# First group's GLU before the v projection, and the convolution's window copied from SBUF to SBUF

### What is the reference?

```python
def gmlp_spatial_gating(z, ln_g, ln_b, w_s, b_s):
    z = jax.nn.gelu(z)
    u, v = jnp.split(z, 2, axis=-1)
    v = layer_norm(v, ln_g, ln_b)
    ...   # w: w_s masked by chunks of 64 in blocks of 128 positions, 4 heads
    sg = jnp.einsum('hij,bnjhc->bnihc', w, vb) + b_s.T[None, None, :, :, None]
    return u * sg.reshape(bsz, s, A_WIDTH)

def conformer_conv_module(z, conv_w, conv_b, ln_g, ln_b):
    a, g = jnp.split(z, 2, axis=-1)
    h = a * jax.nn.sigmoid(g)
    h = lax.conv_general_dilated(h, ...) + conv_b    # causal, depthwise, 31 taps, 512 channels
    h = layer_norm(h, ln_g, ln_b)
    return jax.nn.silu(h)

def reference(x, ...):          # d = 1024, hidden width of the FFN 2816
    xn = rms_norm(x, norm1_g)
    z = jnp.einsum('bsd,de->bse', xn, w_in)                 # 1024 -> 2048
    y_a = gmlp_spatial_gating(z[..., :1024], ...)           # u, v of 512
    y_b = conformer_conv_module(z[..., 1024:], ...)         # a, g of 512
    h = x + jnp.einsum('bse,ed->bsd', jnp.concatenate([y_a, y_b], -1), w_out)
    h = h + swiglu(rms_norm(h, norm2_g), w_gate, w_up, w_down)
    return rms_norm(h, final_norm_g)
```

### What was edited?

- The first group's order on TensorE becomes: four transposes, GLU 0 (in two halves of 256 tokens), GLU 1, v, GLU 2, the halo, GLU 3. The weights are laid out and loaded in six pieces in that order, then u. The bias row's matmul and copy move behind the transposes of the second tile. The taps' diagonals (`cw`) are built before the first GLU product instead of after the first group. VectorE scales tiles 5 to 7 at other places.
- From the second group on, the GLU products go from their SBUF staging straight into the window (16 copies per half); GpSimd copies the window's 28 old columns from its end to its start, and VectorE keeps the last three columns of each product. The first group still goes by DRAM.
- The last tile's normalisation: square root on ScalarE, reciprocal on VectorE and two products on VectorE, instead of power on GpSimd, products ahead of it, and a scaling on each of ScalarE and VectorE.

```diff
@@ sync_program
+            def copy_hs(g, hf):
+                sp.wait_ge(s["v_glu"], glu_of(g, 2 * hf + 1) + 1)
+                sp.wait_ge(s["g_hh"], 4 * (g - 1) + 2 * hf + 2)
+                for sh in range(4):
+                    for m in range(4):
+                        sp.dma_start(out=hs[32 * sh:32 * sh + 32, 8 * hf + m:8 * hf + m + 5:4, 28:HSC],
+                                     in_=hst[32 * m:32 * m + 32, 2 * hf:2 * hf + 2, 4 - sh:516 - sh]).then_inc(s[f"d_hc{hf}"], 16)
...
             sp.wait_ge(s["d_wb0"], 16)
+            sp.dma_start(out=wstf[:], in_=wst_d.rearrange("p (h i) -> p h i", h=4)).then_inc(s["d_wst"], 16)
+            store_h(0, 0)
+            store_h(0, 1)
+            sp.wait_ge(s["d_wb3"], 16)
             sp.wait_ge(s["a_sq1"], 4)
             for k in range(4):
                 load_x(4 + k)
-            store_h(0, 0)
-            store_h(0, 1)
+            store_h(0, 2)
             sp.wait_ge(s["v_gluh"], 1)
...
-            store_h(0, 2)
             transpose_tile(tile_of(4))
             store_h(0, 3)
             transpose_tile(tile_of(5))
             transpose_tile(tile_of(6))
             transpose_tile(tile_of(7))
-            load_hs(0, 0)
-            load_hs(0, 1)
+            load_hs(0)
+            load_hs(1)
             for g in range(1, NG):
...
-                store_h(g, 0)
+                copy_hs(g, 0)
                 if g == NG - 1:
-                    transpose_tile(1 + NT)
-                    transpose_tile(1 + NT + 1)
-                store_h(g, 1)
-                if g < NG - 1:
-                    for k in range(4):
-                        sp.wait_ge(s["a_sq1"], tile_of(4 * g + k) + 1)
-                        load_x(4 * g + 4 + k)
-                load_hs(g, 0)
+                    for j in range(3):
+                        transpose_tile(1 + NT + j)
+                else:
+                    for j in range(4):
+                        sp.wait_ge(s["a_sq1"], tile_of(4 * g + j) + 1)
+                        load_x(4 * g + 4 + j)
+                copy_hs(g, 1)
                 if g == NG - 1:
-                    transpose_tile(1 + NT + 2)
-                store_h(g, 2)
-                store_h(g, 3)
-                transpose_tile(1 + NT + 3 if g == NG - 1 else tile_of(4 * g + 4))
-                load_hs(g, 1)
-                if g < NG - 1:
-                    for j in range(1, 4):
+                    transpose_tile(1 + NT + 3)
+                else:
+                    for j in range(4):
                         transpose_tile(tile_of(4 * g + 4 + j))
@@ pool_program
-            gp.wait_ge(s["d_x0"], 16)
-            load_win(0, 0, 2048, "d_wv0")
             x_rsqrt(0)
-            load_win(0, 2048, 4096, "d_wv1")
+            gp.wait_ge(s["d_x1"], 16)
+            load_win(0, 2048, "d_wb0")
             x_rsqrt(1)
-            load_win(1, 0, 4096, "d_wb0")
+            load_win(2048, 4096, "d_wb1")
             x_rsqrt(2)
-            load_win(2, 0, 4096, "d_wb1")
+            load_win(8192, 10240, "d_wv0")
             x_rsqrt(3)
-            load_win(3, 0, 4096, "d_wu")
+            load_win(10240, 12288, "d_wv1")
             x_rsqrt(4)
+            load_win(4096, 6144, "d_wb2")
+            load_win(6144, 8192, "d_wb3")
+            load_win(12288, 16384, "d_wu")
...
                 if i >= 1:
+                    for k in range(4):
+                        gp.wait_ge(s["p_cv"], 4 * (i - 1) + k + 1)
+                        gp.tensor_copy(out=hs[:, 4 * k:4 * k + 4, 0:28], in_=hs[:, 4 * k:4 * k + 4, 512:HSC]).then_inc(s["g_hh"], 1)
@@ tensor_program
+            def z_b_first():
+                pe.wait_ge(s["d_wb0"], 16)
+                bg, ba = ZB_BANKS[0]
+                wait_bank(bg, ba)
+                for hf in range(2):
+                    pe.wait_ge(s["a_T"], 2 * hf + 2)
+                    for b, c0 in ((bg, 128), (ba, 0)):
+                        for dc in range(8):
+                            ins = pe.matmul(bank(b)[:, 256 * hf:256 * hf + 256], lhsT=win_b[:, 0, dc, c0:c0 + 128],
+                                            rhs=xsT[0][:, dc, 256 * hf:256 * hf + 256], start=(dc == 0), stop=(dc == 7))
...
             transposes(0, 0)
             transposes(1, 1)
-            z_v_half(0, 0)
+            pe.wait_ge(s["d_bs"], 16)
+            pe.matmul(bank(6), lhsT=ones[0:1, :], rhs=bsrow[0:1, :], start=True, stop=True).then_inc(s["p_bs"], 1)
+            held[6] = (s["a_bs"], 1)
             transposes(2, 0)
-            z_v_half(1, 0)
             transposes(3, 1)
-            z_v_half(2, 0)
-            z_v_half(0, 1)
-            z_v_half(1, 1)
+            z_b_first()
             transposes(HALO_N, 0, HALO)
-            z_v_half(3, 0)
-            z_v_half(2, 1)
-            z_v_half(3, 1)
+            z_b(0, 1)
+            for hf in range(2):
+                for j in range(4):
+                    z_v_half(j, hf)
+            z_b(0, 2)
+            z_halo()
...
+            z_b(0, 3)
@@ vector_program, glu
+                if g < NG - 1:
+                    dve.scalar_tensor_tensor(out=hist[g % 2][:, k, 1:4], in0=sig[m % 2][:, 509:512], scalar=1.0,
+                                             in1=bank(b)[:, 509:512], op0=ALU.add, op1=ALU.mult)
+                if g >= 1:
+                    dve.wait_ge(s["v_glu"], m - 3)
+                    dve.tensor_copy(out=hst[:, k, 1:4], in_=hist[(g - 1) % 2][:, k, 1:4])
+                dve.scalar_tensor_tensor(out=staging(m), in0=sig[m % 2], scalar=1.0, in1=bank(b), op0=ALU.add,
                                          op1=ALU.mult).then_inc(s["v_glu"], 1)
@@ vector_program, first group's end
                     xs_tile(4)
                     glu(glu_of(0, 3), ZB_BANKS[3][1])
-                    xs_tile(5)
...
                 for h in range(4):
                     gate_u(i, h)
-                    if i == 0 and h < 2:
-                        xs_tile(6 + h)
+                    if i == 0 and h == 0:
+                        xs_tile(5)
+                    elif i == 0 and h == 1:
+                        xs_tile(6)
+                        xs_tile(7)
@@ vector_program, output_last
+                dve.wait_ge(s["a_sq3"], NT)
+                dve.tensor_scalar(out=ss3e, in0=ss3[:, t:t + 1], scalar1=RMS_EPS, scalar2=1.0, op0=ALU.add,
+                                  op1=ALU.mult).then_inc(s["v_eps"], 1)
+                output(NT - 2)
+                dve.wait_ge(s["a_std"], 2)
+                dve.reciprocal(out=r3[:, t:t + 1], in_=std).then_inc(s["v_r3"], 1)
+                dve.wait_ge(s["v_r3"], 1)
...
+                for lo in (0, 512):
+                    dve.scalar_tensor_tensor(out=ot[3][:, lo:lo + 512], in0=xres[:, t, lo:lo + 512], scalar=r3[:, t:t + 1],
+                                             in1=g3row[:, lo:lo + 512], op0=ALU.mult, op1=ALU.mult).then_inc(s["v_out"], 1)
```

More of the change, by code:

```diff
@@ L121, in build_program @@
         win_f = place(o_win, [128, 4 * 4096], BF16)
-        win = win_f.rearrange("p (q c n) -> p q c n", q=4, c=8)
+        win_b = win_f[:, 0:8192].rearrange("p (k c n) -> p k c n", k=4, c=8)
+        win_v = win_f[:, 8192:12288].rearrange("p (c n) -> p c n", c=8)
+        win_u = win_f[:, 12288:16384].rearrange("p (c n) -> p c n", c=8)
         o_wout = region(16384)
@@ L134, in build_program @@
         stats = sb([128, 256], F32)
+        hist = [sb([128, 4, 4], BF16) for _ in range(2)]
         o_xs = region(4096)
@@ L139, in build_program @@
         vn = [place(o_v + 4096 + 1024 * j, [128, 512], BF16) for j in range(4)]
-        o_u = region(10240)
+        o_u = region(10272)
         uT = [place(o_u + 2048 * i, [128, 512], F32) for i in range(2)]
         tmp = place(o_u + 4096, [128, 512], F32)
-        hst = [place(o_u + 6144 + 1024 * i, [128, 512], BF16) for i in range(2)]
+        hst = place(o_u + 6144, [128, 4, 516], BF16)
         sig = [sb([128, 512], F32) for _ in range(2)]
@@ L182, in build_program @@
         ss3h = stats[:, 221:222]
+        ss3e = stats[:, 222:223]
+        std = stats[:, 223:224]
         HALO_N = 4
@@ L197, in staging, with copied @@
         def staging(m):
-            if m in (2, 3):
-                return hst2[m - 2], s[f"d_hst{m}"], 16
-            return hst[m % 2], s[f"d_hst{m % 2}"], 16 * ((m - 4) // 2 + 2 if m >= 4 else 1)
+            return hst[:, m % 4, 4:516]
+        def copied(g, k):
+            if g == 0:
+                return s[f"d_hs{k // 2}"], 64
+            return s[f"d_hc{k // 2}"], 256 * g
         def load_count(p):
@@ L208, in build_program @@
         ZV_BANKS = [2, 3, 4, 5]
+        ZV0_BANKS = [6, 7, 0, 1]
         E1_BANKS = [6, 7, 0, 1]
@@ L239, in store_h, with load_hs @@
                 sp.wait_ge(s["v_glu"], m + 1)
-                buf, done, _ = staging(m)
-                sp.dma_start(out=h_d[128 * k:128 * k + 128, lo:lo + 512], in_=buf).then_inc(done, 16)
-            def load_hs(g, hf):
```

(137 more changed lines are left out.)

39 lines of the change are left out of this document (11 added, 28 removed).

### What does the profiler show before the change?

How to read it: one execution, slowest core, us unless ns; L and a number is a source line. 1 busy time by engine, 2 the same in 40 slices (tenths; PEclk the granted TensorE clock), 3 DMA queues, 4 the chain that set the end, 5 groups by cost and what they waited for, 6 DMA issues and landing times.

```text
span 709.9 us, 11019 instructions; the slowest of 8 cores (702.9 to 709.9 us)
## 1 busy us (share of the span) xinstructions
PE 681.6 (96%) x3632; PEld 317.5 (45%) x3696; DVE 308.5 (43%) x371; ACT 183.3 (26%) x301; POOL 96.2 (14%) x216
## 2 busy tenths in 40 slices
PE   4998999999999999999999999999999999999995
PEld 1543544543544544444444444444444444444442
DVE  2477266265464254523323233233333333356535
ACT  4442553553353341111111111111111111123213
POOL 2322233233202310100100000100010000011102
PEclk9999999999999999999999999999999999999998
DMA  8988994397179754391640000730016300022212
GB/s 193 180 209 148 139 230 78 81 164 120 47 126 151 102 82 84 85 160 37 92 87 0 1 1 0 119 60 1 0 18 103 60 0 1 1 90 90 118 60 118
DMA packets 52184, 61.00 MB, mean 86 GB/s; under 512 B 32002, under 2 KB 42370, under 8 KB 51108
## 3 DMA queue, kind: packets, MB, share of 16 engines
q1 hardware_dynamic: 46340, 36.45, 22.7%
q0 software_dynamic: 5648, 23.60, 21.1%
q10 hardware_dynamic: 144, 0.26, 0.1%
HBM read 66.03 MB, written 10.52 MB: 108 GB/s over the span
## 4 chain that ended last, share of the span: by engine, by line
PE 77%; DMA 14%; issue 2%; SPq 2%; DVE 2%; ACT 1%; POOL 1%; POOLq 0%; DVEq 0%; ACTq 0%
PE psall L591 43%; PE psall L604 19%; DMA h_scratch<-arena 4%; PE psall L573 4%; PE psall L529 4%; DMA arena<-arena 4%; PE psall L471 2%; PE psall L619 2%; DMA arena<-w_in 2%; DMA arena<-x 2%; DMA arena<-h_scratch 2%; SPq L253 1%; PE psall L544 1%; PE psall L516 1%; DMA arena<-bsb 1%
## 5 line engine op out<-in xcount | busy, mean ns | idle before, releaser
L591 PE MATMUL psall<-arena 128*128 128x512 bf16 x1379 | 314.3, 379 | 2.6 <-DMA arena<-w_up 0.7
L591 PEld LDWEIGHTS psall<-arena 128*128 128x128 bf16 x1408 | 137.5, 98 | 167.2 <-issue 2.0
L604 PE MATMUL psall<-arena 128*128 128x512 bf16 x627 | 148.5, 379 | 0.7
L983 DVE TENSOR_TENSOR arena<-arena,psall 128x512 bf16<-128x512 f32 x88 | 60.5, 688 | 191.5 <-PE psall L591 183.6
L812 ACT ACTIVATE arena<-psall 128x512 f32<-128x512 f32 x88 | 52.2, 595 | 315.9 <-PE psall L591 315.9
L989 DVE TENSOR_TENSOR arena<-arena,psall 128x1024 f32<-128x1024 f32 x72 | 88.0, 1222 | 84.1 <-PE psall L604 84.1
L604 PEld LDWEIGHTS psall<-arena 128*128 128x128 bf16 x640 | 62.5, 98 | 75.8 <-issue 0.5
L729 ACT ACTIVATE arena<-arena 128x1024 bf16<-128x1024 f32 (+2 forms) x50 | 52.0, 1040 | 104.1 <-DVE arena L975 43.6
L332 POOL TENSOR_SCALAR arena<-arena 128x1 f32<-128x1 f32 (+1 forms) x80 | 23.8, 298 | 274.4 <-ACT arena L729 206.5
L471 PE MATMUL psall<-arena 128*128 128x512 bf16 x248 | 56.1, 379 | 0.4
L573 PE MATMUL psall<-arena 128*128 128x512 bf16 x251 | 55.6, 379 | 0.3
(11 more groups left out here) (72 smaller groups left out, 316.5 us busy)
## 6 DMA issues: line engine op xcount, KB each, us to landing
arena<-h_scratch SPq DMA_DIRECT2D x32, 270.0 KB, 8.3
arena<-x SPq DMA_DIRECT2D x16, 512.0 KB, 10.2
y<-arena SPq DMA_DIRECT2D x15, 512.0 KB, 2.6
arena<-w_gate POOLq DMA_DIRECT2D x9, 512.0 KB, 8.5
arena<-w_up POOLq DMA_DIRECT2D x9, 512.0 KB, 12.6
arena<-w_in POOLq DMA_DIRECT2D x3, 1024.0 KB, 18.5
arena<-w_down POOLq DMA_DIRECT2D x3, 1024.0 KB, 8.8
arena<-w_down POOLq DMA_DIRECT2D x2, 1280.0 KB, 19.6
```

What stands on the lines that cost most here:

```text
L591: ins = pe.matmul(bank(bk), lhsT=wt[:, 1024 * c + 128 * dc:1024 * c + 128 * dc + 128], rhs=hnT[g][:, dc, :], start=(dc == 0), stop=(dc == 7))
L604: ins = pe.matmul(bank(bk + hf), lhsT=actT[ui % 2][:, c, 128 * j:128 * j + 128], rhs=wdb[p % 2][:, 1024 * c + 512 * hf:1024 * c + 512 * hf ...
L983: dve.tensor_tensor(out=actT[ui % 2][:, c, :], in0=sl[m % 2], in1=bank(PU_BANKS[m % 2]), op=ALU.mult).then_inc(s["v_act"], 1)
```

### How long did it take before?

| | |
|---|---|
| time, median of 3 runs | 712.91 us |
| profiled execution | 711.45 us, span of its slowest core 709.9 us |
| spans of the 8 cores | 702.9 to 709.9 us |
| TensorE busy | 681.6 us, 96% of the span |
| VectorE, ScalarE, GpSimd busy | 308.5, 183.3, 96.2 us |
| matmuls of the FFN's gate and up (L591) | 43% of the chain that ended last |

### What was predicted before the run?

TensorE, busy for 96% of the span, was taken to bound the kernel. Groups 1 to 3 gave 1.0 us and the tail 0.8, head and first convolution together 0: 712.9 - 1.0 - 0.8 = 711.1 us, between 706.0 and 714.5.

### Faster or slower?

The kernel now needs 3.5% more time.

The changed kernel took 737.57 us (median of three executions, 736.37 to 738.72) against 712.77 us: a ratio of 1.0351, 95% interval 1.0316 to 1.0386. It is 3.5% slower, some 25 us. One execution of four, in which the cores of one die ran at a lower clock, is left out here, as are two of four in the third experiment and one of eight of the kernel before measured beside the experiments.

The account below looks back on a forecast made before the run.

Parts of the forecast that it names:

- the term for groups 1 to 3: Groups 1 to 3: SBUF copies replace store and load, 32 issues instead of 12 per group; 1 us off.
- the way to the slow side: hs loads go out 2 us later and many issues hold later transposes up by 2 us: 715 us; slower had chance 0.12.
- The head: Second tile's transposes start after 3.35 us of idling; moving the bias row behind them puts TensorE about 1 us ahead.
- The first convolution: Its second half waits 2.39 us for hs; gap stays, loads up to 2 us later swallow the head's gain; 0 for both.
- the 4.1 us that the prediction put on the gap: First convolution's second half: 2.39 us wait for hs, then 64 matmuls in 5.32 instead of 3.64 us; about 4.1 us.
- four transposes of 3.54 us: First group: SyncE still issues the hs loads behind these, so earlier GLU products do not remove the convolution's gap.
- The tail: Last tile's normalisation: square root, reciprocal and two half-tile products, about 2.0 us, replace 2.8 us; 0.8 us less.

Follow-up runs that it names:

- the third experiment: Changed kernel, only that TensorE computes the first group's GLU 3 ahead of the row sums for the bias: 733.11 and 734.04 us, ratio 1.0287 to before.

### Why was the prediction wrong?

The prediction said 711.1 us, 706.0 to 714.5; measured were 737.6 us.

- **Main cause, shown.** From the second group on, the change replaces 4 stores and 8 loads by 32 copies per group, and SyncE issues each in about 0.64 us (0.60 and 0.04 between), 16 in a block of 10 to 11.5 us. The loads of the next group's x and the transposes for the FFN stand behind such a block. ScalarE squares x between two GELUs of the u projection, so TensorE idles 5.31 and 6.66 us in groups 1 and 2; in group 3 VectorE waits 8.71 us for a transpose and TensorE 5.35 us for VectorE. With the loads of x alone issued ahead of the copies, and the copies unchanged, the kernel took 725.1 us (12.5 us less than the changed kernel); with two transposes alone ahead of them 733.4 us (4.2 us less). These two orders are 16.7 of the 24.8 us.
- **The step that failed: "TensorE has only a few waits here, 2.1 us for the transposes among them; I take 1 us off."** That is the term for groups 1 to 3, where the copies replace stores and loads. It read the slack from the kernel before, which has none of the waits that the change makes. In the trace it is the loss between the first convolution and the third output projection: 29.3 - 6.4 = 22.9 us on the slowest cores, 19.3 in the mean of all eight; with the loads and transposes ahead of the copies and the first group's order mended as well, about 1 us of that mean is left. The prediction did count 32 issues against 12 and named late transposes as the way to the slow side, but at 2 us, and without the loads of x; its range ended at 714.5 us, below even this way's 715.
- **What that would have taken.** Rows of before had the price: SyncE's loads of the window took 1.80 us for four, 0.45 each, so 16 in a row are an estimated 7 us. The first load of x for the next group went out at 82.28 us and landed 8.8 us later, and ScalarE squared it at 92.53: a slack of 1.5 us in group 1, and about 2 us for the tightest load of group 2. A block of 7 us or more did not fit ahead of these loads.
- **The head: "TensorE comes out about 1 us ahead."** The bias row was moved behind the transposes of the second tile to save part of a wait of 3.35 us. Up to the first GLU and v the waits grew by about 1 us instead: 7.7 us for VectorE's scaling of the tiles, where before it was 3.4 for that, 2.4 for the bias row's load and 0.9 for weights. The larger loss came later in the first group: TensorE was 8.0 us late at the first spatial gating. With v behind the first GLUs, VectorE's layer norms of v end at 43.0 us, and in its order the mask of the gating weights, GLU 2 and the halo's product come behind them. The row sums of the gating weights, which TensorE computes for the bias, waited for these, 3.71 us, and GLU 3 stood behind the row sums. With GLU 3 alone put ahead of the row sums, the gating started 6.5 us earlier and the kernel took 733.1 and 734.0 us, about 4 us less.
- **The first convolution: "I take 0."** The prediction held that the gap ahead of its second half would not close and that it would swallow what the head gains. The gap did not close: TensorE waits 1.66 + 1.69 us for the halves instead of 2.39. On the slowest cores 1.6 of the 8.0 us came back, since both halves keep their full rate (3.64 us each instead of 3.64 and 5.32); but the slow half of before stands only on core 0, the slowest. On the other seven both halves took 3.64 us, so the 4.1 us that the prediction put on the gap were the price on one core, and in the mean of all eight nothing came back. The hs loads went out 9 us later (last issue 67.13 instead of 58.25 us), since the whole group was late; forecast were up to 2 us. The "four transposes of 3.54 us" ahead of them are the landing time of one; the median of the four was 2.8 us.
- **The clock.** Behind each gap the matmuls ran slowly. Stretches of the changed kernel (columns: stretch, length, busy time of PE, PEld, DVE, ACT, POOL, then granted clock, DMA share, GB/s):

```profile
107.00:114.00 7.00, 7.00 (x21) 2.58 (x21) 5.67 (x7) 3.36 (x7) 1.72 (x5) 0.62 1.05 210
114.00:125.00 11.00, 11.00 (x53) 5.00 (x51) 4.87 (x5) 4.50 (x8) 2.34 (x7) 1.00 0.62 78
```

  After 5.31 us of idling the granted clock of the next 7 us is 0.62 of full speed (a mix of 1.2 and 2.4 GHz), then 1.00 again. So the gap cost more than its length: 8 matmuls at 3.57 instead of 1.89 us, 64 at 14.98 instead of 13.98, 2.7 us in all. The prediction counted such a price for one gap (5.32 - 3.64 us); the changed kernel has four. The Trainium skill ("TensorE: Matmul & The Clock Gate", Part 1: The HAM clock gate) says that the clock has these two levels and that idling brings the lower one; this trace agrees: 0.62, between the two, after the gap, and 1.00 later.
- **The tail: "0.8 us less."** A square root on ScalarE with a reciprocal and two products on VectorE replaced the power on GpSimd for the last tile. From TensorE's last matmul to the end of the span it took 709.9 - 701.97 = 7.9 us before and 737.1 - 730.27 = 6.8 us after: 1.1 us less, as forecast in kind.
- **What stays open.** With the loads of x and two transposes ahead of the copies, and GLU 3 ahead of the row sums, the kernel took 717.7 us, still 0.7% above before (0.45 to 0.91%). In the mean of its eight cores 3.8 of the 5.7 us are there behind the first convolution, so most of the rest is the first group's new order; the last transposes still stand behind the second block of copies (TensorE waits 2.31 us on the slowest core). Neither was tried alone, nor was the copy from SBUF to SBUF tried with fewer or longer issues, so what the copies' traffic costs by itself is not shown.

The Trainium skill ("DMA: Bandwidth & Descriptors", Issuing engines are not separate DMA queues) says that the time the issuing sequencer takes to start a DMA "is usually small relative to the DMA itself". One by one that holds here in part: an issue takes 0.60 us at the median, a sixth of the 3.6 us after which a copy lands. But 16 in a row took 11.45 us, and the run with the loads of x ahead of them shows that this is the cost that counts.

### What carries over to other kernels?

When a change multiplies the DMA issues of an engine, lay that engine's program out as a time line: issues times the time of one, and every transfer that comes behind them, with the instruction that waits for it. The transfer whose consumer comes soonest goes first: here a load of x had 1.5 us of slack, while the copies issued from 88.45 us on are first read by the convolution at 136.37. A path that moves fewer bytes (here 32 copies of 64 KB per group in place of 4 stores of 128 and 8 loads of 270) can lose by what stands behind its issues. When work is reordered, look for the one small instruction in an in-order engine that waits for another engine's end of chain, and put independent work ahead of it. And compare more than the slowest core: a gap that it shows, with its price, may be missing on the others.

### What was not expected of the hardware?

An issue of a copy from SBUF to SBUF took SyncE 0.60 us at the median (585 ns at the least, 1,814 at the most, of 96), one of a load of the window from DRAM 0.446 us (318 ns at the least, of 32), though a copy moves 64 KB and a load 270 KB. The copies landed a median of 3.6 us after issue, the loads 8.3 us. Why the smaller transfer takes longer to issue is not shown.
